# A two-layer decoder trunk on eight cores: first loads of x over two queues, the first C pair ahead of the convolution, and two gate chunks moved inside the mixer

**Profiler page.** One profiled execution on the slowest core, in us unless ns is written; L12 is line 12 of the kernel. 1 busy time (PEld: TensorE's weight loads), 2 busy tenths in 40 slices (PEclk: granted clock), 3 DMA queues, 4 the chain that ended last, 5 costly groups with the idle time before them and its releaser, 6 DMA issues.

```text
span 1553.2 us, 25547 instructions; the slowest of 8 cores (1540.0 to 1553.2 us)
## 1 busy us (share of the span) xinstructions
PE 1478.5 (95%) x8696; PEld 840.4 (54%) x8770; DVE 761.5 (49%) x1318; ACT 571.9 (37%) x1135; POOL 443.9 (29%) x661
## 2 busy tenths in 40 slices
PE   4799999999899999999999999999998999999996
PEld 1354444445665666666565544444566566666654
DVE  4464433432876444372368444343187644433267
ACT  2355543002253653211235544300225365321045
POOL 1514351112612551111441625111161255111110
PEclk9899999999999999999999999999999999999998
DMA  8727554455536548435466455445553754553643
GB/s 174 132 60 173 78 92 70 88 80 88 103 57 98 78 69 150 70 57 94 72 104 115 72 83 90 73 85 80 89 104 64 93 78 68 87 84 81 124 109 111
DMA packets 116636, 142.74 MB, mean 92 GB/s; under 512 B 50496, under 2 KB 59616, under 8 KB 116448
## 3 DMA queue, kind: packets, MB, share of 16 engines
q0 software_dynamic: 59408, 106.08, 45.0%
q1 hardware_dynamic: 57104, 35.04, 8.3%
HBM read 232.13 MB, written 16.95 MB: 160 GB/s over the span
## 4 chain that ended last, share of the span: by engine, by line
PE 86%; DVE 5%; DMA 4%; issue 3%; ACT 1%; SPq 0%; DVEq 0%; POOL 0%; ACTq 0%; POOLq 0%
PE pb L471 49%; PE pb L696 28%; PE pb L484 5%; DMA R<-gd 2%; PE pb L509 1%; DMA WS<-w_in 1%; PE pb L554 1%; PE pb L569 1%; DMA H<-xt 1%; DVE H L929 1%; DVE RS L1089 1%; DVE RS L1090 0%; DVE R L1074 0%; DVE R L1100 0%; SPq L1377 0%
## 5 line engine op out<-in xcount | busy, mean ns | idle before, releaser
L471 PE MATMUL pb<-N,WS 128*128 128x384 bf16 (+2 forms) x3588 | 632.2, 337 | 14.6 <-DVE R L1100 7.2
L471 PEld LDWEIGHTS pb<-N,WS 128*128 128x128 bf16 x3616 | 354.6, 98 | 284.5 <-issue 20.1
L696 PE MATMUL pb<-R,WS 128*128 128x512 bf16 (+2 forms) x2540 | 457.7, 337 | 1.1
L696 PEld LDWEIGHTS pb<-R,WS 128*128 128x128 bf16 x2560 | 250.1, 98 | 196.9 <-issue 1.0
L1180 DVE TENSOR_SCALAR pb<-pb 128x512 f32<-128x512 f32 (+2 forms) x320 | 189.4, 596 | 257.5 <-PE pb L471 238.6
L781 ACT ACTIVATE SQ<-H 128x512 bf16<-128x512 f32 (+2 forms) x256 | 139.5, 547 | 446.7 <-DVE H L1187 390.5
L881 ACT ACTIVATE R<-pb 128x512 bf16<-128x512 f32 (+2 forms) x320 | 162.1, 514 | 211.6 <-DVE pb L1180 211.2
L471 PE MATMUL pb<-R,WS 128*128 128x512 bf16 (+2 forms) x1005 | 190.3, 339 | 4.1 <-ACT R L841 3.1
L1186 DVE TENSOR_TENSOR pb<-pb,RS 128x512 f32<-128x512 f32 (+2 forms) x80 | 47.6, 596 | 287.6 <-PE pb L696 287.4
L1255 POOL DMA_DIRECT2D WS<-w_down x128 | 67.7, 532 | 383.9 <-PE pb L696 285.9
L471 PEld LDWEIGHTS pb<-R,WS 128*128 128x128 bf16 x1016 | 99.6, 98 | 83.1 <-issue 6.6
(11 more groups left out here) (142 smaller groups left out, 1101.6 us busy)
## 6 DMA issues: line engine op xcount, KB each, us to landing
WS<-w_up POOLq DMA_DIRECT2D x128, 256.0 KB, 4.2
WS<-w_down POOLq DMA_DIRECT2D x128, 256.0 KB, 4.4
WS<-w_in POOLq DMA_DIRECT2D x59, 256.0 KB, 5.2
WS<-w_out POOLq DMA_DIRECT2D x32, 256.0 KB, 5.3
WS<-w_pg POOLq DMA_DIRECT2D x32, 256.0 KB, 4.4
H<-xt SPq DMA_DIRECT2D x16, 256.0 KB, 10.7
yt<-H SPq DMA_DIRECT2D x2, 2048.0 KB, 11.3
gd<-R SPq DMA_DIRECT2D x12, 256.0 KB, 2.9
```

What stands on the lines that cost most here:

```text
L471: ins = nc.tensor.matmul(pb[:, 0:cols], self.slot(i)[:, k0 + k, :], rhs(k), start=(at == 0), stop=(at == len(order) - 1))
L696: ins = nc.tensor.matmul(pb[:, 0:t.w], self.slot(i)[:, k, :], self.HID[:, kq * 8 + k, t.lo:t.lo + t.w], start=(kq == 0 and k == 0), stop=( ...
```

**Timings so far.**

| | before |
|---|---|
| times | 1556.71, 1558.1, 1670.47 us (median 1558.1) |
| the profiled execution's own time | 1554.25 us |
| its span (slowest core; all cores) | 1553.2 us (1540.0 to 1553.2) |
| TensorE busy | 1478.5 us, 95% of the span |
| VectorE / ScalarE / GpSimd busy | 761.5 / 571.9 / 443.9 us |
| TensorE's share of the chain of waits | 86% |
| TensorE busy in 0 to 70 us, 70 to 140 us | 41.4 us, 62.8 us |
| TensorE busy in 1500 to 1553 us | 36.6 us |

**Reference program.**

```python
def trunk_layer(h, p_i, st_a, st_p, st_c, pos0, ...):      # twice, then a final rms_norm
    n = rms_norm(h, g_mix)
    a_v, a_g, u_b, c_b, c_c, c_x = split(n @ w_in, [384, 384, 256, 384, 384, 384])
    glu = a_v * sigmoid(a_g)
    ya = causal_depthwise_conv(concat([st_a, glu]), conv_a_w) + conv_a_b        # width 31
    out_a = silu(layer_norm(ya, ln_a_g, ln_a_b))
    pooled = trailing means of u_b over 2/4/8/16 positions, minus the token
    out_b = (pooled per group @ pool_w) * pool_scale
    out_c = c_b * causal_depthwise_conv(concat([st_c, c_c * c_x]), conv_c_w)    # width 3
    h = h + concat([out_a, out_b, out_c]) @ w_out
    h = h + square(relu(rms_norm(h, g_mlp) @ w_up)) @ w_down
    return h + sigmoid(rms_norm(h, g_ple) @ w_ple_gate) * (p_i @ w_ple_proj)
# d_model 1024, d_ff 4096, per-layer embedding 256, two layers
```

**Change tried.** The loads: the first tile's x chunks alternate between SP's queue (even) and ScalarE's (odd, behind the parameters), nothing waits between them and the taps and the second tile, and GpSimd begins its eight weight loads when x chunk 0 is there instead of waiting for chunk 7. The squares of the first norm get 12 buffers in place of 3.

The order of pass 0: in the second tile the A chunks come ahead of U, the first of them paced by the rows of the norm; the C pair (`cc`, `cx`) of chunk 0 for both tiles moves from ahead of convolution group 4 to ahead of group 0, with its width-3 convolution on VectorE (`conv_c_rows`) also ahead and its products (`conv_c_products`) behind the centring. The diagonal blocks are built piecewise between the gated rows.

Passes 1 to 3: gate chunks 2 and 3 move from behind all C chunks to behind C chunk 0, on TensorE, ScalarE and VectorE alike. In passes 1 and 3 ScalarE copies the other `cc` tiles ahead of the samples' norm (`ln_s`). The read of shuffled chunk 1 is issued ahead of the write of chunk 2. In the last norm GpSimd scales the first tile in place of VectorE.

```diff
-    def squares(t): ...
+    out = [s for c in range(8) for s in sq(t_a, c) + sums(t_a, c)] + rest(t_a)
+    out += [("u", "", i, t_a) for i in range(2)] + [("a", "", 0, t_a)] + sq(t_b, 0, 1) + [("a", "", 1, t_a)] + sq(t_b, 2, 3, 4)
+    out += [("a", "", 2, t_a)] + sq(t_b, 5, 6, 7) + sums(t_b, *range(8)) + rest(t_b)
+    return out + [("a", "", j, t_b) for j in range(3)] + [("u", "", i, t_b) for i in range(2)]
...
+        self.XQ = [carve("R", [512], BF16, lo=sums + i * 1024) for i in range(12)]
+        self.V0 = carve("R", [10, 128], F32, lo=5 * SEGW * 2)
...
         if n == 0:
-            out[4:4] = [("c", 0, t) for t in tiles]
+            out[0:0] = [("c", 0, t) for t in tiles]
         else:
-            out += [("c", 0, tiles[0]), ("ln", 0, None)] + [("c", 0, t) for t in tiles[1:]] + [("silu", 0, None)]
+            out += [("c", 0, tiles[0]), ("ln", 0, None)] + [("c", 0, t) for t in tiles[1:]]
+            out += ([("ln_s", 0, None)] if seg else []) + [("silu", 0, None)] + gates(2, 3)
...
-        return out + [("c", 2, t) for t in tiles] + [("pool", 0, None)] + gates(2, 3, 4, 5)
+        return out + [("c", 2, t) for t in tiles] + [("pool", 0, None)] + gates(4, 5)
...
+            for t in tiles if n == 0 else []:
+                cc(0, t)
+                cx(0, t)
             for g in range(6):
-                if n == 0 and g == 4:
-                    for t in tiles:
-                        cc(0, t)
-                        cx(0, t)
                 conv(n, g)
...
-            gates(n - 1, 2, 3, 4, 5)
+                if j == 0:
+                    gates(n - 1, 2, 3)
+            gates(n - 1, 4, 5)
...
+        nc.scalar.dma_start(out=self.PRM[:], in_=self.prm).then_inc(*M.dma("prm_in"))
+        for c in range(1, 8, 2):
+            nc.scalar.dma_start(out=self.H[:, c, ...], in_=self.xt[:, c, ...]).then_inc(*M.dma("x_in%d_t0" % c))
...
         def conv_c(n, l, seg, j):
+            conv_c_rows(n, l, seg, j)
+            conv_c_products(n, seg, j)
...
+            if n == 0:
+                for t in tiles:
+                    gated_x(n, 0, t)
+                conv_c_rows(n, l, seg, 0)
             for g in range(6):
...
-            conv_c(n, l, seg, 0)
+            if n > 0:
+                conv_c(n, l, seg, 0)
+                gates(n - 1, 2, 3)
             gated_a(n, 0)
...
-        load(0)
-        load(1)
-        pool.wait_ge("x_in7", 0)
-        for i in range(2, NSLOT):
+        pool.wait_ge("x_in0_t0")
+        for i in range(NSLOT):
             load(i)
...
-        pool.wait_ge("x_in_t1")
+        pool.wait_ge("x_in3_t1")
...
+            if what == "fo" and kind == "fin" and t.li == 0:
+                pool.wait_ge("rs", kind, LAST, t.idx)
+                chained(nc.gpsimd.tensor_tensor(h, h, self.root(kind, LAST, t), op=ALU.mult))
+                nc.gpsimd.tensor_scalar(h, h, self.gain(kind, LAST, m), None, op0=ALU.mult)...
...
-            for c in range(8):
+            for c in range(0, 8, 1 if t.idx else 2):
...
-        sp.wait_ge("x_in7", 0)
         nc.sync.dma_start(out=self.WT, in_=self.wt[0]).then_inc(*M.dma("wt_in", 0))
         load_x(SEG_TILES[0][1])
...
             shuffle_in(n, 0)
+            shuffle_in(n, 1)
             shuffle_out(n, 2)
-            shuffle_in(n, 1)
```

More of the change, by code:

```diff
@@ L137, in first_steps, with sq, sums @@
     t_a, t_b = SEG_TILES[0]
-    def squares(t):
-        return [("sq", "nx", c, t) for c in range(8)]
+    def sq(t, *cs):
+        return [("sq", "nx", c, t) for c in cs]
+    def sums(t, *cs):
+        return [("sum", "nx", c, t) for c in cs]
     def rest(t):
[L143 to L148, removed]
+        return [("norm", "nx", 0, t)] + [("nm", "nx", c, t) for c in range(8)]
+    out = [s for c in range(8) for s in sq(t_a, c) + sums(t_a, c)] + rest(t_a)
+    out += [("u", "", i, t_a) for i in range(2)] + [("a", "", 0, t_a)] + sq(t_b, 0, 1) + [("a", "", 1, t_a)] + sq(t_b, 2, 3, 4)
+    out += [("a", "", 2, t_a)] + sq(t_b, 5, 6, 7) + sums(t_b, *range(8)) + rest(t_b)
+    return out + [("a", "", j, t_b) for j in range(3)] + [("u", "", i, t_b) for i in range(2)]
 def later_steps(n):
@@ L213, in h_label @@
     if n + 1 <= 1:
-        return ("x_in%d" % c, t.idx) if t.idx == 0 else ("x_in_t%d" % t.idx,)
+        return ("x_in%d_t%d" % (c, t.idx),) if t.idx < 2 else ("x_in_t%d" % t.idx,)
     return "h", "ple", n - 1, c, t.idx
@@ L349, in rings @@
     def rings(self):
-        self.sig_of, self.sq_of, self.fin_of = {}, {}, {}
+        self.sig_of, self.sq_of, self.fin_of, self.first_of = {}, {}, {}, {}
         def ring(of, size):
@@ L360, in ring @@
             return put
-        sig, sq, fin = ring(self.sig_of, 2), ring(self.sq_of, NSQ), ring(self.fin_of, 8)
+        sig, sq, fin, first = ring(self.sig_of, 2), ring(self.sq_of, NSQ), ring(self.fin_of, 8), ring(self.first_of, 12)
         for n, (l, seg) in enumerate(PASSES):
@@ L369, in rings @@
                 elif what == "sq":
-                    sq((kind, n - 1, m, t.idx), ("sum", kind, n - 1, m, t.idx))
+                    first((kind, n - 1, m, t.idx), ("sum", kind, n - 1, m, t.idx))
             for what, j, t in self.mix_order(n):
@@ L410, in u_rows, with v_rows @@
         return self.UTW[n == 0][0:2]
+    def v_rows(self, n, j):
+        return self.V0 if n == 0 and j == 0 else self.V
     def window_rows(self, n):
@@ L428, in root @@
     def root(self, kind, n, t):
-        if kind == "mlp":
+        if kind == "mlp" or kind == "fin" and t.li == 0:
             return self.RS[:, t.lo:t.lo + t.w]
@@ L507, in sums @@
             key = (kind, n, c, t.idx)
-            q = self.FQ[self.fin_of[key][0]] if kind == "fin" else self.SQ[self.sq_of[key][0]]
+            if n < 0:
+                q = self.XQ[self.first_of[key][0]]
+            else:
+                q = self.FQ[self.fin_of[key][0]] if kind == "fin" else self.SQ[self.sq_of[key][0]]
             nc.tensor.matmul(pb[:, 0:t.w], self.ONB[:], q[:, 0:t.w],
@@ L518, in mix_rows, with fresh_rows, rows @@
             return lambda k: self.N[:, k, t.lo:t.lo + t.w]
+        def fresh_rows(t):
+            def rows(k):
+                pe.wait_ge("n", "nx", -1, k, t.idx)
+                return self.N[:, k, t.lo:t.lo + t.w]
+            return rows
         def a_step(n, what, kind, m, t):
@@ L528, in a_step @@
                 av = ("av", n, m, t.idx), ("glu", n, m, t.idx), sv
+                if n == 0 and m == 0 and t is SEG_TILES[0][1]:
+                    side_by_side([ag, av], fresh_rows(t), t.w, range(8), "all")
+                    return
                 rhs = mix_rows(n, t)
@@ L536, in a_step @@
                 elif m == 0:
[L537 to L541, removed]
+                    side_by_side(us, fresh_rows(t), t.w, range(8), "all")
             elif what == "gate":
@@ L778, in square @@
         def square(kind, n, c, t):
-            q = ring(*((self.FQ, self.fin_of) if kind == "fin" else (self.SQ, self.sq_of)), (kind, n, c, t.idx))
+            if n < 0:
+                q = ring(self.XQ, self.first_of, (kind, n, c, t.idx))
+            else:
+                q = ring(*((self.FQ, self.fin_of) if kind == "fin" else (self.SQ, self.sq_of)), (kind, n, c, t.idx))
             act.wait_ge(*h_label(kind, n, c, t))
@@ L806, in u_copy, with ln_root, ln_samples @@
             ins.then_inc(*M.inc("us", n, i, t.idx))
+        def ln_root(n, sfx, rstd):
+            act.wait_ge("var" + sfx, n)
+            nc.scalar.activation(rstd, rstd, AF.Ln, bias=self.CST[:, 0:1]).then_inc(*M.inc("lnvar" + sfx, n))
+            act.wait_ge("lnvar" + sfx, n)
+            nc.scalar.activation(rstd, rstd, AF.Exp, scale=-0.5).then_inc(*M.inc("rstd" + sfx, n))
         def ln(n, seg):
             warm(AF.Ln)
[L810 to L816, removed]
+            nc.scalar.activation(self.M2, psum("ln_s", n)[:, 0:128], AF.Square).then_inc(*M.inc("m2", n))
+            ln_root(n, "", self.RSTD)
+            if seg == 1:
+                nc.scalar.activation(self.LNS[:, 0, :], psum("ln_ss", n)[:, 0:16], AF.Square).then_inc(*M.inc("m2_s", n))
+            else:
+                warm(AF.Tanh)
+        def ln_samples(n):
+            ln_root(n, "_s", self.LNS[:, 1, :])
             warm(AF.Tanh)
@@ L856, in mixing @@
                     ln(n, seg)
+                elif what == "ln_s":
+                    ln_samples(n)
                 elif what == "silu":
@@ L883, in step @@
                 ple_tanh(n if what == "ple" else n - 1, m, t)
-        act.wait_ge("prm_in")
+                if what == "ple" and m == 7 and t is SEG_TILES[1][-1]:
+                    warm(AF.Ln)
+        t = SEG_TILES[0][0]
+        nc.scalar.dma_start(out=self.PRM[:], in_=self.prm).then_inc(*M.dma("prm_in"))
+        for c in range(1, 8, 2):
+            nc.scalar.dma_start(out=self.H[:, c, t.h0:t.h0 + t.w], in_=self.xt[:, c, t.h0:t.h0 + t.w]).then_inc(*M.dma("x_in%d_t0" % c))
         act.wait_ge("consts")
```

(51 more changed lines are left out.)

24 lines of the change are left out of this document (12 added, 12 removed).

**Predicted.** TensorE was taken as busy for 95% of the span, so only its idle time could go. About 10 us in pass 0, 2 for all passes and 1 for the tail: 13 off some 1557, or 1544 us, range 1534 to 1553.

**Outcome.** The edit saved 1.1% of the run time.

| | before | changed |
|---|---|---|
| times, median of all executions | 1558.2 us | 1541.2 us |
| times, median without the execution named below | 1558.1 us | 1539.9 us |
| profiled execution, own time | 1554.25 us | 1542.41 us |
| its span (all cores) | 1553.2 us (1540.0 to 1553.2) | 1541.4 us (1532.6 to 1541.4) |
| mean span of the eight cores | 1547.3 us | 1536.0 us |

The ratio is 0.9888, with a 95% interval of 0.9871 to 0.9906: about 17 us faster, 1.1%. In one execution of each kernel (1670.5 and 1668.6 us) the cores of one die ran at a lower granted clock; the ratio, and every time of a kernel from here on, leaves such executions out. TensorE's work is the same, so its idle time went.

What follows compares the result with a forecast made beforehand.

Steps and rivals of the forecast that it cites:

- need two banks each, which the same late VectorE must empty; the wait moves more than it goes: In passes 1 to 3, moved gates fill the 3.59 us wait for chunk 0's products, but mostly only move it.
- The 5 us a pass that the forecast feared at worst: Passes 1 to 3: the gates' banks stall TensorE some 5 us each; with delayed x, 1570 us; slower by over 2%: 0.02.
- Copying C ahead of the samples' norm helps VectorE a little: 2 us for all passes, by estimate, and 1 us for the tail.: ScalarE's C copies ahead of the samples' norm help VectorE: 2 us gained over all passes, plus 1 us for the tail.
- now stand ahead of its reading of the first convolution group ... I take back 3 us: Pass 0: VectorE's two products and width-3 convolution, some 5 us, delay its first convolution reading; 3 us taken off the gain.
- The start is paced by transfers: In the first 95 us transfers set the pace; starting them at once closes a pause where about 6 us are lost.
- perhaps 4 us earlier: Start of pass 0: with weights and x sharing the engines, U begins perhaps 4 us earlier than 21.87 us.
- The tail, forecast at 1 us: End of the kernel: 1 us gained.
- the 10 us of the forecast: Pass 0: what starts at 93.38 us starts near 84, so about 10 us are gained.

**Why the prediction was right in the sum, and wrong in its parts.**

Forecast were 1544 us and 1534 to 1553; 1541.2 us were measured (median of all; 1539.9 without the longest execution). The time is inside the range, but the forecast put 10 of its 13 us into pass 0, 2 into the later mixers and 1 into the tail. In the mean of the cores the profiles show 3.0, 6.0 and 2.5 (the mixers: 7.3 us gained from sums to down of passes 1 and 3 and 1.3 in pass 1's convolution, 2.6 lost in pass 2). That one term too large and two too small came near the right sum is luck.

**The main cause.** The largest part of the gain, 7.3 of the 11.9 us by which TensorE's end moved in the mean of the cores, comes from the mixers of passes 1 and 3, by two parts of the change that help each other: gate chunks 2 and 3 behind C chunk 0, and ScalarE's C copies ahead of the samples' norm. From the layer norm's last sum to the first down projection a pass took, in the mean of the cores:

| passes 1 / 3 | samples' norm first | C copies first |
|---|---|---|
| gates behind all C chunks | 205.3 / 205.3 us (before) | 203.4 / 203.5 us |
| gates behind chunk 0 | 204.7 / 204.9 us | 201.5 / 201.8 us (changed) |

With the gates put back the kernel took 1549.5 us, with the samples' norm first 1546.3 us, with both as changed 1539.9 us. The reason is in VectorE's order and ScalarE's. With the norm first VectorE waits for ScalarE's copy of a `cc` tile in the middle of chunk 0: 2.77 us in the changed kernel with the norm put first, and 2.65 us before the change, as VectorE's timeline of before shows:

```profile
437.67 0.19 DVE L1030 TENSOR_TENSOR SQ<-SQ,pb 128x48 f32<-128x48 f32 x1
440.51 0.56 DVE L1074 TENSOR_TENSOR R<-pb,R 128x384 f32<-128x384 f32 x1 [2.65 <-ACT R L852]
```

With the copies first that product starts 0.1 us after the instruction ahead of it, and TensorE's wait for chunk 0's products falls from 3.59 us to 1.56 us, even with the gates behind all chunks:

```profile
447.93 10.74 PE L481 MATMUL pb<-N,WS 128*128 128x272 bf16 x72 [1.56 <-DVE R L1147]
```

The moved gates do not fill this wait: it is 1.63 us with them, and stands between them. What goes with them are TensorE's later waits in the C chunks and the pooling map, so that the waits over 0.3 us in this stretch sum to 1.6 us in place of 3.6 to 3.7. With the gates moved and the norm first TensorE waits 3.7 to 3.9 us in the gates, and behind it the granted clock was 0.50 to 0.63 for 4 us in 13 of the 16 cases (eight cores, two passes); these took 204.4 to 205.8 us, and the three that kept 1.00 took 203.7 to 203.8. So part of what the two changes give only together, about 1 us a pass, is a clock that does not fall.

**The gates "need two banks each, which the same late VectorE must empty; the wait moves more than it goes".** Right for the gates alone (0.6 us and 0.4 us gained with the norm first), right for the wait itself, which moved into the gates, and right for pass 2, where the gates cost 1.8 us (195.8 us with them behind chunk 0, 194.0 with them behind all chunks, in an otherwise unchanged kernel): before the change there was no wait there to fill. Wrong for passes 1 and 3 as changed, where they gave 1.8 to 1.9 us each. The 5 us a pass that the forecast feared at worst came in no pass.

**"Copying C ahead of the samples' norm helps VectorE a little: 2 us for all passes, by estimate, and 1 us for the tail."** This is the term that failed. It gave 1.8 to 1.9 us a pass without the moved gates and 3.2 us a pass with them, so over 6 us in passes 1 and 3 together. The row of 3.59 us, TensorE's wait for chunk 0's products, was read as a matter of TensorE's order, when 2.0 us of it were made by one table load and a norm of 16 columns that stood ahead of two copies in ScalarE's order.

**VectorE's products and the width-3 convolution "now stand ahead of its reading of the first convolution group ... I take back 3 us".** The mechanism was right, but 3 us is less than half of its size, 6.4 us. TensorE waited 6.27 us, and then ran at 0.50 of its clock (the 1.2 GHz level) for the next 4.6 us, as the granted clock of 74.4 to 79 us says. VectorE was also slower than its later rows let expect: the three instructions of the width-3 convolution took 6.16 us while GpSimd's window sums and their copy ran, and 3.32 us when they ran behind them. With that part of VectorE's work moved behind two or three readings, the same kernel took 1535.0 us, and pass 0 was shorter by 6.4 us. The Trainium skill, page "SBUF — State Buffer", section "Who interferes with whom", says that a VectorE instruction with two SBUF inputs contends with a GpSimd instruction that reads SBUF, and that one in a two-port mode does too. The trace agrees as far as it goes: the two instructions of the three with two SBUF inputs grew from 1.29 and 1.28 us to 2.72 and 1.86, and GpSimd's copy beside them took 1.93 us where the same copy took 1.03 in the kernel with that work later.

**The start is paced by transfers: U "perhaps 4 us earlier" than 21.87 us, the second tile's first projection from 52.30 to about 44, and what starts at 93.38 (the rest of the C chunks) near 84.** U came only 0.8 us earlier (21.03 us): x now shares the engines with the weights, and ScalarE's last square had to wait for x until 17.25 us, where before the last seven squares ran without a wait from 14.18 us. But the second tile's projection came at 42.29 us, better than forecast. Putting the old loads back, in the new order, cost 4.7 us at the convolution's start (69.7 against 65.0) and the kernel took 1546.2 us; the rest of the 11.1 us won up to there (4.2 us, and the C pair's 6.9 us done before it) is the new order. Of these 11 us, 3.0 are left at pass 0's first down projection: the wait of 6.3 us with the slow clock behind it took most, and 1.1 us went from the sums on, where VectorE now has a window mean (1.28 us) between C chunks. That last part is read from the trace only. With the old loads put back that projection started 1.6 us later than before the change, so as it stands the new order is carried by the loads; with VectorE's part of the early C chunk behind its first readings it started 9.4 us earlier than before, near the 10 us of the forecast.

**The tail, forecast at 1 us.** It was 2.5 in the mean, of which about 2.0 are the change. Before, VectorE paced the last gates, with a scaling of the first tile between each two of them; the timeline of VectorE before shows one such step of 1.42 us:

```profile
1533.17 0.61 DVE L929 SCALAR_TENSOR_TENSOR H<-H,PRM,pb 128x384 f32<-128x384 f32 x1
1533.69 0.43 DVE L1108 SCALAR_TENSOR_TENSOR R<-R,pb 128x272 f32<-128x272 f32 x1
1534.23 0.44 DVE L1111 SCALAR_TENSOR_TENSOR H<-R,H 128x272 f32<-128x272 f32 x1
1534.59 0.61 DVE L929 SCALAR_TENSOR_TENSOR H<-H,PRM,pb 128x384 f32<-128x384 f32 x1
```

In the changed kernel GpSimd does these scalings, though slowly (1.00 and 1.24 us for what VectorE did in 0.61), and VectorE is free for the gates. On the slowest cores it took 45.5 us from the last down projection to TensorE's last gate before and 44.0 after, and from there to VectorE's final run of 15 scalings 5.3 us before (1538.3 to 1543.6) and 4.8 us after (1525.9 to 1530.6). A table load of ScalarE, which the changed kernel also does earlier, is not what brings it: before, the load ran under that final run. The other 0.5 us of the mean is how the cores fell: a core's tail took 50.3 or some 51.8 us before and 48.2 or some 49.9 after, and the longer one on five cores before, on two after, and on three to seven in the profiles of the other kernels. No run undid the tail by itself, so this part rests on the traces.

**The slowest core.** The kernel's time is that of its slowest core, and cores differ by how long the convolution of passes 1 and 3 waits for the shuffle's last read. With the gates put back the mean span of the cores in the profiles was 5 us above the changed kernel's, but the kernel's median 9.6 us: the slowest core waited 6.39 us for that read in pass 1. Holding five weight loads off that shuffle brought pass 1's stretch from the convolution to the layer norm's sums from 19.3 to 15.6 us in the mean, so the loads beside it make the wait there; the kernel took 1546.1 us, not clear of the 1549.5 by the intervals, as the same stretch of pass 3 grew by 2.3 us. Moving the gates also puts a half-sized weight beside the shuffle, in place of a full one: the five kernels with it took 15.5 to 16.4 us in pass 1's stretch, the two without it and with nothing held off 17.7 and 19.3. That this weight is the reason was not tried by itself. How much of the changed kernel's 17 us this is can't be said from one profile for each kernel; means of the cores account for 11.9, and the rest is in how executions and cores differ.

**What to carry to other kernels.**

A wait for a late reader of a buffer is first searched for in the reader's own order: filling it with other work that needs the same reader gave 0.5 us a pass, taking a small norm out of the reader's way 1.8 to 1.9, and both together 3.5 to 3.8. Filling put where nothing waits costs (1.8 us in pass 2). Work that is brought forward on one engine stands in front of what the next engine reads: here it was worth 6.4 us to put it behind the first readings, where it also ran behind, and not beside, another engine's work on the same memory.

**What the runs showed of the hardware.**

- Three VectorE instructions on 128x1024 f32 in SBUF took 6.16 us beside GpSimd's window sums and their copy, and 3.32 us behind them; the readings of PSUM with one SBUF input beside GpSimd kept their 0.69 us (the kernel with VectorE's part later, 65.89 us).
- Behind a wait of 6.27 us the granted clock was 0.50 from 74.4 to 79 us and 0.98 from 79 to 87; behind a wait of 2.26 us in pass 1 it was 0.57 from 417 to 421 us. A wait can cost more than its length, and need not: behind one of 3.90 us on core 5 of the kernel with the samples' norm first it stayed 1.00, behind equal waits on other cores of the same execution it was 0.50 to 0.58.
- Eight cores with the same program differ by up to 7 us in one stretch (14.9 to 22.0 us), by how long TensorE waits in it for a 256 KB read; with five weight loads held off that read the same stretch took 14.8 to 16.8 us.
